# A wide first weight panel, split in pieces, at the start of a two-block transformer kernel

**Trace summary.** How to read it: one execution, slowest core, us unless ns; L and a number is a source line. 1 busy time by engine, 2 the same in 40 slices (tenths; PEclk the granted TensorE clock), 3 DMA queues, 4 the chain that set the end, 5 groups by cost and what they waited for, 6 DMA issues and landing times.

```text
span 943.1 us, 15455 instructions
## 1 busy us (share of the span) xinstructions
PE 927.6 (98%) x6182; PEld 855.4 (91%) x6182; DVE 675.0 (72%) x957; ACT 577.2 (61%) x818; POOL 142.0 (15%) x131
## 2 busy tenths in 40 slices
PE   8999999999999999999999999999999999999997
PEld 8988899999988888788999998888988999988886
DVE  4796768989954677786889986467664576874655
ACT  6958866666643677785766664357564576454443
POOL 5203203343410000000143331001000000000011
PEclk9999999999999999999999999999999999999999
DMA  9754267767576554436767755546645554555651
GB/s 289 232 181 149 75 179 203 208 185 206 195 271 222 194 171 170 135 118 168 208 189 193 208 184 217 185 174 219 224 134 179 179 179 135 181 198 202 197 177 50
DMA packets 159655, 173.66 MB, mean 184 GB/s; under 512 B 4126, under 2 KB 120464, under 8 KB 159584
## 3 DMA queue, kind: packets, MB, share of 16 engines
q1 hardware_dynamic: 157248, 167.06, 56.3%
q0 software_dynamic: 2160, 5.41, 1.8%
q10 hardware_dynamic: 176, 0.20, 0.1%
HBM read 171.59 MB, written 1.07 MB: 183 GB/s over the span
## 4 chain that ended last, share of the span: by engine, by line
PE 83%; DVE 7%; ACT 5%; issue 3%; DMA 1%; POOL 1%; POOLq 0%; ACTq 0%; DVEq 0%
PE bank L968 30%; PE bank L939 29%; PE bank L1001 16%; DVE w_lo L1675 2%; ACT w_hi L1316 2%; PE bank L989 2%; PE bank L1032 1%; DMA w_raw<-in_ab_w_in 1%; PE bank L1106 1%; DVE x_lo L1689 1%; ACT le L1434 1%; PE bank L1052 0%; ACT L1434 0%; DVE small L2020 0%; PE bank L1200 0%
## 5 line engine op out<-in xcount | busy, mean ns | idle before, releaser
L1675 DVE TENSOR_TENSOR w_lo<-w_raw,w_hi 128x2048 fp32r<-128x2048 f32 x154 | 352.2, 2291 | 173.9 <-ACT w_hi L1316 173.5
L1316 ACT ACTIVATE w_hi<-w_raw 128x2048 fp32r<-128x2048 f32 x155 | 296.8, 1919 | 215.4 <-PE bank L968 93.1
L968 PE MATMUL bank<-x_hi,w_hi 128*128 128x256 f32 x720 | 200.2, 278 | 0.5 <-DVE w_lo L1675 0.3
L968 PE MATMUL bank<-x_lo,w_hi 128*128 128x256 f32 x720 | 198.0, 275 | 0.0
L968 PE MATMUL bank<-x_hi,w_lo 128*128 128x256 f32 x720 | 198.0, 275 | 0.0
L968 PEld LDWEIGHTS bank<-x_hi,w_hi 128*128 128x128 f32 x720 | 138.2, 192 | 2.1 <-issue 0.7
L968 PEld LDWEIGHTS bank<-x_lo,w_hi 128*128 128x128 f32 x720 | 138.2, 192 | 0.1
L968 PEld LDWEIGHTS bank<-x_hi,w_lo 128*128 128x128 f32 x720 | 138.2, 192 | 0.0
L939 PE MATMUL bank<-w_hi,x_hi 128*128 128x512 f32 x348 | 134.8, 387 | 1.7 <-DVE kaT L1839 1.0
L939 PE MATMUL bank<-w_lo,x_hi 128*128 128x512 f32 x348 | 132.1, 380 | 0.0
L939 PE MATMUL bank<-w_hi,x_lo 128*128 128x512 f32 x348 | 131.9, 379 | 0.0
(11 more groups left out here) (372 smaller groups left out, 1471.8 us busy)
## 6 DMA issues: line engine op xcount, KB each, us to landing
w_raw<-in_ffn_up SPq DMA_DIRECT2D x88, 512.0 KB, 5.1
w_raw<-in_w_in SPq DMA_DIRECT2D x35, 1024.0 KB, 5.2
w_raw<-in_ffn_down SPq DMA_DIRECT2D x22, 1024.0 KB, 5.0
w_raw<-in_ab_w_in SPq DMA_DIRECT2D x13, 1024.0 KB, 5.7
w_raw<-in_ple_gate SPq DMA_DIRECT2D x8, 1024.0 KB, 5.0
w_raw<-in_c_w_in SPq DMA_DIRECT2D x6, 1024.0 KB, 5.2
w_raw<-in_ab_w_out SPq DMA_DIRECT2D x4, 1024.0 KB, 5.1
w_raw<-in_w_mem_kv SPq DMA_DIRECT2D x4, 1024.0 KB, 6.1
```

Source lines behind the costliest of these rows:

```text
L968: mm = pe.matmul(bank[b][:, c * 256:c * 256 + 256].rearrange("p (b h) -> p b h", h=2), wv[w][:, k, c * P:(c + 1) * P], x[:, k, :].rearrang ...
L1316: act.activation(w_hi(n), raw[n % RAW][:, :], ACT.Copy).then_inc(*mark("weights_hi", ("hi", n)))
L1675: dve.tensor_tensor(w_lo(n), raw[n % RAW][:, :], plain(w_hi(n)), ALU.subtract).then_inc(*mark("weights_lo", ("lo", n)))
```

**Old kernel.**

| what | value |
| --- | --- |
| time, median of 3 runs (lowest to highest) | 944.07 us (943.05 to 946.01) |
| time of the profiled execution | 944.8 us |
| its span | 943.1 us |
| TensorE (PE) busy | 927.6 us, 98% |
| VectorE (DVE) busy | 675.0 us, 72% |
| ScalarE (ACT) busy | 577.2 us, 61% |
| share of PE in the chain that ended last | 83% |
| w_hi of a whole panel (ACT), mean | 1919 ns |
| w_lo of a whole panel (DVE), mean | 2291 ns |
| PE busy from 0 to 10 us | 7.12 us, warm-up transposes among it |
| PE's waits from 0 to 140 us on DVE, beside that on kaT | x_lo 0.6 us, w_lo 0.3 us |
| DVE busy from 50 to 60 us | 10.00 us |
| ACT busy from 80 to 120 us | 34.65 us |

**Computes.**

```python
def rmsnorm(x, g):
    xf = x.astype(jnp.float32)
    y = xf * lax.rsqrt(jnp.mean(xf * xf, axis=-1, keepdims=True) + EPS)
    return (y * g.astype(jnp.float32)).astype(x.dtype)

h = x
...
    hn = rmsnorm(h, mix_norm[i])
...
        h = h + mixer_ab(hn, ab_w_in[j], lower_bounds[j], hg_out_norm[j], ab_w_out[j])
...
AB_SPLITS = [SB_WIDTH] * 3 + [HG_QK] * 2 + [HG_V] * 2   # 512 columns each, 1024 x 3584 in all
```

**Modification.**

- The weight order changes. The first panel is the first half (rows 0 to 511) of the recurrence's values, a W panel; then come the two decay panels, then qb, qa and ka, and the second half of the values (rows 512 to 1023) follows behind ka. The values' sum stays in PSUM banks 6 and 7 in between.
- The first panel and the first decay panel are loaded, split and multiplied in 4 pieces each, the next two in 2 pieces each. The high part of the very first piece is made by VectorE.
- The transposes of x go column block by column block (8 steps of two transposes, 4 before the first panel and 4 inside it) instead of in pairs of blocks ahead of it; one group of 12 warm-up transposes is left instead of two.
- The small loads of gains and convolution weights (19 transfers) are issued by the queue engine SP, after the first two panels, instead of by GpSimd at the start.
- The row of the normalization's factors is made inside panel 2, at block 6.
- The F panels 1 to 8 get banks 5, 4, 3, 2, 5, 4, 5, 4 in place of 4 + n % 4, and the steps of the stick-breaking scores (sb_scores, sb_exp) move among the recurrence's scores, which have one panel less between them.

```diff
--- before.py
+++ after.py
@@ -33,7 +33,7 @@
 RAW, RING = 3, 3
 ROOM, HI_SHIFT, LO_SHIFT = 64, 16, 48
 WARM_UP = 12
-PIECES = {0: 4, 1: 2}
+PIECES = {0: 4, 1: 4, 2: 2, 3: 2}
 MAGIC = float(0x5F3759DF)
 
@@ -148,9 +148,12 @@
             block, half = (i % 2, i // 2) if stage in HALVES_FIRST else (i // 2, i % 2)
             out.append((stage, i, name, "W", (idx, starts[block], block, half)))
 
+    wide("ib", "ab_w_in", ((2560,),), (0,))
+    later_half = out.pop()
     for stage, at in (("fb", 2048), ("qb", 1536), ("qa", 0), ("ka", 512)):
         cols(stage, "ab_w_in", at, 2, "F", (0,))
-    for stage, at in (("ib", 2560), ("va", 1024), ("gb", 3072)):
+    out.append(later_half)
+    for stage, at in (("va", 1024), ("gb", 3072)):
         wide(stage, "ab_w_in", ((at,),), (0,))
     wide("wo0", "ab_w_out", ((0,), (512,)), (0,))
@@ -193,6 +196,8 @@
 
 def block_done(stage, block):
 
+    if stage == "ib":
+        return last_of(stage)
     return FIRST[stage] + (2 + block if stage in HALVES_FIRST else 2 * block + 1)
 
@@ -215,7 +220,7 @@
 def splits_later(n):
 
     stage, i = PANELS[n][:2]
-    return (stage in PRODUCERS and i >= 2) or stage.startswith("pp") or stage in ("mk", "mv") or n in (FIRST["qs"] + 1, last_of("qs"), FIRST["gb"], last_of("gb"), last_of("bra") - 1, last_of("bra"))
+    return (stage in PRODUCERS and i >= 2) or stage.startswith("pp") or stage in ("mk", "mv") or n in (0, 1, FIRST["qs"] + 1, last_of("qs"), FIRST["gb"], last_of("gb"), last_of("bra") - 1, last_of("bra"))
 
@@ -251,11 +256,16 @@
         out.append(("split", first + 3 + RING))
 
     out.append(("setup", 0))
-    for half in range(2):
-        out.extend([("warm_up",), ("turn", "mix0", 2 * half), ("turn", "mix0", 2 * half + 1)])
-        out.extend([("split_piece", 0, 2 * half), ("split_piece", 0, 2 * half + 1)])
-    out.extend([("square", "mix0", 0), ("split_piece", 1, 0), ("split_piece", 1, 1), ("square", "mix0", 1), ("stats", "mix0"), ("split", 2)])
-    gemm("fb")
+    out.extend([("warm_up",), ("piece_hi", 0, 0)])
+    for k in range(4):
+        out.append(("turn1", k))
+        if k:
+            out.append(("piece_hi", 0, k))
+        out.append(("piece_lo", 0, k))
+    out.extend([("square", "mix0", 0), ("piece_hi", 1, 0), ("piece_lo", 1, 0), ("turn1", 4), ("piece_hi", 1, 1), ("piece_lo", 1, 1)])
+    out.extend([("turn1", 5), ("turn1", 6), ("turn1", 7), ("piece_hi", 1, 2), ("piece_lo", 1, 2), ("piece_hi", 1, 3), ("piece_lo", 1, 3)])
+    out.extend([("piece_hi", 2, 0), ("piece_lo", 2, 0), ("square", "mix0", 1), ("stats", "mix0"), ("piece_hi", 2, 1), ("piece_lo", 2, 1)])
+    out.extend([("piece_hi", 3, 0), ("piece_lo", 3, 0), ("rows", "mix0"), ("piece_hi", 3, 1), ("panel", 0), ("panel", 1), ("piece_lo", 3, 1), ("split", 4), ("panel", 2)])
     out.extend([("setup", 1), ("hg_decay",), ("panel", FIRST["qb"]), ("hg_keys",), ("panel", FIRST["qb"] + 1)])
 
@@ -263,14 +273,16 @@
         out.extend([("panel", first + n), ("hg_scale", ORDER[n])])
     for n, li in enumerate(ORDER[:-1]):
         out.append(("hg_scores", li))
-        if 2 <= n < 6:
-            out.append(("sb_scores", n - 2))
-        if 3 <= n < 6:
-            out.append(("sb_exp", n - 3))
+        if 2 <= n < 5:
+            out.append(("sb_scores", n - 1))
+            out.append(("sb_exp", n - 2))
         out.append(("hg_mask", li))
-        if n == 5:
+        if n == 4:
             out.append(("sb_exp", 3))
-        out.append(("panel", first + 3 + n))
+        if n < 5:
+            out.append(("panel", first + 3 + n))
+        if n == 1:
+            out.append(("sb_scores", 0))
         if n + 3 < len(ORDER):
             out.append(("hg_scale", ORDER[n + 3]))
...
 INSIDE = {(k, j) for k, *js in TURN_INSIDE.values() for j in js}
+FIRST_BANKS = {1: 5, 2: 4, 3: 3, 4: 2, 5: 5, 6: 4, 7: 5, 8: 4}
 ROWS_AFTER = {FIRST["fb"]: "mix0", FIRST["up0"]: "ffn0", FIRST["up1"]: "ffn1", FIRST["qs"]: "mem", FIRST["vb"] + 1: "blk2"}
@@ -572,6 +585,8 @@
 
         def pb(n):
 
+            if n in FIRST_BANKS:
+                return FIRST_BANKS[n]
             return 6 + PANELS[n][1] if PANELS[n][0] == "mk" else 4 + n % 4
 
@@ -632,7 +647,7 @@
             return (*DEST[k], 0, {2 * j: [("xl", k, j)] for j in range(4)})
 
         for s in ("qb", "gb", "fb", "qa", "ka", "ib", "va"):
-            XIN[s] = normed("mix0")
+            XIN[s] = (*DEST["mix0"], 0, {k: [("xl", "mix0", k)] for k in range(KT)})
         XIN["wo0"] = (XH, XL, 0, {**{k: [("xl", "sb", k)] for k in range(4)}, 4: [("xl", "hg", 0)], 6: [("xl", "hg", 1)]})
         XIN["wo1"] = (YH, YL, 0, {k: [("xl", "sw", k)] for k in range(8)})
@@ -694,13 +709,41 @@
...
+            def panel_part(n, j):
+
+                stage, i, name, kind, (idx, where, *part) = PANELS[n]
+                blocks, width, col = (4, 512, where[0]) if kind == "W" else (KT, 256, where)
+                size = blocks // PIECES[n]
+                if n >= RAW:
+                    sp.wait_ge(*at(("lo", n - RAW)))
+                src = io[name][idx[0]][P * size * j:P * size * (j + 1), col:col + width].rearrange("(k p) n -> p k n", p=P)
+                dst = raw[n % RAW][:, :].rearrange("p (k n) -> p k n", k=blocks)[:, size * j:size * (j + 1), :]
+                sp.dma_start(dst, src).then_inc(*mark(f"panel_part{n}_{j}", ("raw_part", n, j), by=16))
+
             for half in range(2):
-                c, k = slice(512 * half, 512 * half + 512), slice(4 * half, 4 * half + 4)
+                c = slice(512 * half, 512 * half + 512)
                 load(h[:, :, c], io["x"][0].rearrange("(t p) d -> p t d", p=P)[:, :, c], f"x{half}")
-                name, (idx, where) = PANELS[0][2], PANELS[0][4]
-                src = io[name][idx[0]][512 * half:512 * half + 512, where:where + 256].rearrange("(k p) n -> p k n", p=P)
-                sp.dma_start(raw[0][:, :].rearrange("p (k n) -> p k n", k=KT)[:, k, :], src).then_inc(*mark(f"panel_half{half}", ("raw_half", half), by=16))
-            for n in range(1, len(PANELS)):
+                for j in range(4):
+                    panel_part(half, j)
+            vrow = xn[:, 0, 0:640].rearrange("p (g c) -> p g c", g=5)
+            for name, pre, r0, n in VEC_LOADS[1:]:
+                src, g, q = rows(name, pre), r0 // P, r0 % P
+                if name in ("q_norm", "k_norm"):
+                    for k in range(2):
+                        load(vrow[q:q + 1, g, 64 * k:64 * k + 64], src.rearrange("(a c) -> a c", a=1), "vectors")
+                else:
+                    src_rows = src.rearrange("l (a c) -> (l a) c", c=P) if len(src.shape) == 2 else src.rearrange("(a c) -> a c", c=P)
+                    load(vrow[q:q + n, g, :], src_rows, "vectors")
+            for n in (2, 3):
+                panel_part(n, 0)
+                panel_part(n, 1)
+            for n in range(4, len(PANELS)):
                 panel(n)
                 if n == 6:
...
@@ -894,7 +922,8 @@
                 xh, xl, k0, needs = XIN[stage]
                 wh, wl = w_hi(n), w_lo(n)
                 pieces = PIECES.get(n, 1)
-                pe.wait_ge(*at(("lo_piece", n, 0) if pieces > 1 else ("lo", n)))
+                if pieces < 4:
+                    pe.wait_ge(*at(("lo_piece", n, 0) if pieces > 1 else ("lo", n)))
 
                 def input_ready(k):
 
@@ -907,7 +936,41 @@
                         k, *js = TURN_INSIDE[n]
                         for j in js:
                             turn(k, j)
-                if kind == "W":
+                if n == 0:
+                    wv = [w.rearrange("p (k n) -> p k n", k=4) for w in (wh, wl)]
+                    banks = [wide_bank(stage, 0, t) for t in range(TT)]
+                    for b in banks:
+                        claim(b, ("ev", block_done(stage, 0)))
+                    for k in range(4):
+                        if k == 3:
+                            for late in range(4, KT):
+                                turn1(late)
+                        pe.wait_ge(*at(("hi_piece", n, k)))
+                        pe.wait_ge(*at(("xh", "mix0", k)))
+                        for m, (x, w) in enumerate(((xh, 0), (xl, 0), (xh, 1))):
+                            if m:
+                                pe.wait_ge(*at(("xl", "mix0", k) if m == 1 else ("lo_piece", n, k)))
+                            for t in range(TT):
+                                mm = pe.matmul(as_pairs(bank[banks[t]][:, :]), x[:, k, t * P:(t + 1) * P], in_pairs(wv[w][:, k, :]),
+                                               start=(k == 0 and m == 0), stop=False)
+                elif n == 1:
+                    b = pb(n)
+                    claim(b, ("ev", n))
+                    wv = [w.rearrange("p (k n) -> p k n", k=KT) for w in (wh, wl)]
+                    for p in range(4):
+                        pe.wait_ge(*at(("hi_piece", n, p)))
+                        for m, (x, w) in enumerate(((xh, 0), (xl, 0), (xh, 1))):
+                            if m == 2:
```

(72 more changed lines are left out.)

**Effect.** The kernel now needs 0.52% more time.

The changed kernel takes 948.90 us (median of 9 executions, 946.76 to 951.04) against 944.07 us (942.89 to 946.56): a ratio of 1.0052, 95% interval 1.0038 to 1.0066. The forecast was 942.5 us in a range of 940.2 to 944.8 us, most likely within 0.3%.

The account below looks back on a forecast made before the run. The prediction took TensorE, busy 98% of the span, to bound the kernel. Its terms, 1.8 - 2.0 + 1.0 + 0.7 = 1.5 us gained, led from 944.07 to about 942.5 us, 8 times in 10 between 940.2 and 944.8.

Parts of the forecast that it names:

- the start: First panel on TensorE: first product near 7.3 us instead of 10.34, panel end near 14.0 instead of 15.8; 1.8 us gained.
- The pause of 1.2 us inside the first block: First block of products on TensorE: a pause of about 1.2 us until the block's remaining parts exist.
- the late third panel: Panel 2, loaded behind SP's small transfers, arrives at 17 to 20 us; TensorE waits 1 to 3 us, likeliest 2.0.
- that TensorE bounds the kernel from the first panel on: Whole kernel: TensorE, busy 98% of the span, hardly pauses from the first panel on; gains only at start and few waits.
- no new wait at the scores: Stick-breaking scores: one panel less between them, but their chain keeps its distance to the decay panels; no new wait expected.
- the gone wait: Eviction of ka: TensorE's wait of 1.0 us goes because the values' banks are claimed at the start.
- the 0.7 us of smaller pauses on VectorE: Later in the kernel: some 0.7 us of smaller pauses on VectorE may go too, counted as gain.
- The opposite case: Panel 2 3 us late, scores waiting 2 us behind the decay chain: 2.2 us lost, 946.3 us; no separate chance given.

**Why the prediction was wrong.**

**The main cause.** Up to the scores TensorE does not run free: in both kernels it ends up waiting for a chain of steps on ScalarE and VectorE that begins with the logarithms of the decays. The change lets TensorE start 2.6 us earlier (first product at 7.70 us against 10.34 us), but the chain begins 4.75 us later (36.01 us against 31.26 us), and what follows it became only 3.1 us shorter; low clock behind the new waits makes it worse. Two parts of this were tested on the chip. First, the 19 small loads on SP's queue hold the third and fourth panel back: with them issued by GpSimd again, the kernel took 945.95 us instead of 948.86 us, 2.9 us less. Second, the first two steps of the stick-breaking scores now stand close together on the same two banks, and ScalarE makes the high part of a whole panel before it empties those banks: with that one split put behind the copies as well, the kernel took 942.54 us, another 3.4 us less, and was faster than the kernel before (ratio 0.9981, 0.9970 to 0.9992). The second was tested only on top of the first. Together the two cost 6.3 us by these medians, taken on two chips and with the low clock included; without them the change is worth 1.7 us.

**Right: the start.** A first product near 7.3 us was expected and 7.70 us measured; the end of the first panel near 14.0 us, measured 13.84 us (16.05 us before). The pause of 1.2 us inside the first block did not come: the trace shows no break between its products.

**Right in kind: the late third panel.** The forecast had SP free at about 14 us (13.87 us measured) and TensorE waiting 1 to 3 us; two traces show 1.1 us and 2.6 us. The Trainium skill, "Trainium Kernel Development and Optimization", section "Key Constraints", says that issuing DMAs from several engines saves only the issuing sequencer's time, since all run on the same DMA engines. The trace agrees: what went missing is 7.0 us of SP's issue time, and issuing from GpSimd gave it back: SP then issues the third panel from 6.81 us on instead of 13.91 us.

**Wrong: that TensorE bounds the kernel from the first panel on.** The forecast concluded from TensorE's 98% busy time that the change "can only gain at the start and at the few waits", and charged the late panel only with its own wait. But ScalarE works through its list in order and waited 2.21 and 1.54 us for the late halves of the third and fourth panel, so everything behind them slipped too. Together with the later place of the decay panels this put the logarithms of the decays, with which the chain to the scores begins, at 36.01 us instead of 31.26 us. With the small loads on GpSimd they started at 33.92 us, so 2.1 us of the 4.75 us belong to the loads. Of the other 2.7 us, 1.6 us lie between ScalarE's copy of the gains (vecs) and the logarithms: that stretch takes 7.0 us in every trace with the new order (28.99 to 36.01 us) and 5.4 us in both traces of the kernel before (25.87 to 31.26 us). GpSimd's steps between them are slower; the first took 2.2 us instead of 0.2 us, beside one of VectorE's w_lo subtractions (29.11 to 31.40 us). No run tests the reason, or what mending it would give.

From the logarithms the chain of ScalarE and VectorE (ScalarE waits for VectorE four times in it, 0.9 to 3.1 us) takes nearly the same time to the copies of the first scores in four traces, however early TensorE is; the last row has another order on ScalarE:

| kernel | logarithms start | copies start | between | span | lost to low clock before 935 us | span less that |
| --- | --- | --- | --- | --- | --- | --- |
| after | 36.01 | 71.59 | 35.58 | 944.7 | 1.7 | 943.0 |
| after, second trace | 37.25 | 72.83 | 35.58 | 947.6 | 3.4 | 944.2 |
| loads on GpSimd again | 33.92 | 69.51 | 35.59 | 944.2 | 3.4 | 940.8 |
| fifth panel in another bank | 35.53 | 70.94 | 35.41 | 943.6 | 1.7 | 941.9 |
| loads on GpSimd, and the split behind the copies | 34.11 | 67.90 | 33.79 | 939.5 | 0.0 | 939.5 |

All in us, one traced execution each; the time lost is the sum, over windows of 1 us, of what the granted clock lacks to 1.00. In the first three rows the last column moves with the first to within 0.1 us (943.0 - 36.01, 944.2 - 37.25 and 940.8 - 33.92 are 907.0, 907.0 and 906.9), in the fourth to within 0.6 us (906.4). So in the changed kernel TensorE was tied to this chain up to the scores. That is also why a wait of 1.57 us removed ahead of them, by another bank for the fifth panel, gave nothing (949.67 us): the wait at the scores grew from 1.5 to 2.5 us. The kernel before was tied to it as well, at TensorE's wait of 1.0 us for kaT: its two traces, with logarithms at 31.26 and 30.36 us and 941.4 and 940.5 us of span less the lost time, leave 910.1 us both. The changed kernel is thus 3.1 us shorter behind the logarithms, less than the 4.75 us by which they are later. The split moved behind the copies took another 1.5 us off (905.4 us); the rest of its 3.4 us is probably clock, an estimate from the mean granted clock, 0.9955 over the 12 executions with the loads alone on GpSimd and 0.9968 over the 12 with both.

**Wrong: no new wait at the scores.** The forecast said of the stick-breaking scores that "their chain on VectorE and ScalarE keeps its distance to the decay panels, so I expect no new wait there", and so put this wait at nothing in its sum. This is the step that failed most plainly: mending it, on top of the loads, turned 945.95 us into 942.54 us, from slower than before to faster. The wait was 1.51 us, with 1.7 us of low clock behind it in two of three traces. The step weighed the chain's distance, and neither that the decay panels themselves came later than TensorE's own work, nor the order of the steps beside it. Before, the first and second scores started 7.6 us apart on TensorE (65.11 and 72.67 us); after, TensorE was ready for the second 2.0 us behind the first (72.21 - 1.51 - 68.70), while ScalarE still had 1.9 us of another panel's split and two small copies ahead of emptying the banks. Putting the scores one panel later was no cure: 951.39 us, with a wait of 2.5 us at the end of their chain.

**Not in the sum: the clock.** Behind the wait of 1.51 us at the scores (in two of three traces) and that of 1.74 us near 385 us (in eight of nine) there is a stretch at a granted clock of 0.50, the lower of its two levels (1.2 GHz), in which 1.7 us were lost, in one trace 3.4 us; behind a wait of 2.5 us at the end of the scores' chain it was 3.4 us. The forecast priced waits at their own length. Measured side by side, the mean granted clock was 0.9949 over nine executions of the changed kernel and 0.9970 over 22 of the kernel before; the difference of 0.0021 is 2.0 us of 947 us, an estimate of how much of the 4.4 us between these two (948.86 less 944.48) is clock. The rest, some 2.4 us, is the later chain less the shorter way behind it. The Trainium skill, "TensorE: Matmul & The Clock Gate", section "What's actually happening", says that an idle TensorE falls to 1.2 GHz and activity brings back 2.4 GHz; these traces show that fall behind waits of 1.51 us and 1.74 us. The shorter warm-up is not at fault: the granted clock is 1.00 in every window of 1 us up to 70 us, in all nine traces.

**Right: the gone wait.** The values' banks are claimed at the start, and the wait of 1.0 us for the keys' eviction (kaT) no longer shows. Of the 0.7 us of smaller pauses on VectorE that might go too, the larger, 0.6 us for x_lo, stayed. The opposite case was named (third panel 3 us late, decay chain late, scores waiting 2 us, 946.3 us) and came near to the mechanism; it had neither ScalarE's split ahead of the copies nor the clock, and its time was 2.6 us short.

**What to carry to other kernels.**

When a change lets the busiest engine start earlier or reorders its list, follow the lists of the engines that feed it as well: an in-order engine passes one late transfer on to everything behind it, and two steps that share a bank need the time of whatever the emptying engine does in between. Before repairing a wait, ask whether the waiting engine is merely early: the table of one fixed stretch over several traces shows which chain is the path. A wait that a change removes (here 1.0 us for kaT) may also be the sign that the busiest engine is tied to another's chain, and that it will wait for it again further on. Price a wait of TensorE like those here (1.5 to 2.5 us) at one to three times its length, since 0 to 3.4 us were lost behind it here. Look at the granted clock of every execution, since one trace may be the lucky one.

**What was not expected of the hardware.**

The same wait of TensorE lowers the clock in one execution and not in the next: 1.51 us near 72 us were followed by 1.7 us of lost time in the second trace of the changed kernel and in the one with the small loads on GpSimd, and by none in the first trace of the changed kernel, and the trace with one split moved shows none behind the wait near 383 us either, where other traces lose 1.7 to 3.4 us. A wait of 2.5 us at 102 to 104 us lost 3.4 us (both traces with the scores one panel later), one of 2.5 us near 70 us (the run with the other bank) lost nothing. Unmodified, the kernel before spreads over 942.8 to 946.6 us with mean clocks of 0.999 down to 0.994, the longer times at the lower clocks.

The issue of a small load by SP took 0.25 to 0.64 us in the trace after the change, 7.0 us for 19, as much as the issue of 512 KB (0.46 us before the change); in these traces it is the number of transfers that holds the queue, not their bytes.
